# Recurrent scans of a two-block transformer: weight subtractions and head norms placed elsewhere, output projection by token tile, coarse-level keys multiplied on VectorE

## The edit

- Scans: the keys of levels 5 and 6 are multiplied by VectorE, right behind the queries, instead of by GpSimd. GpSimd waits until VectorE has multiplied all queries of the first group before it prepares the second group.
- The first projection weight subtraction is cut in four quarters, one behind each level and direction of levels 2 and 3 of the first scan; its copy on ScalarE comes at level 1. The second and third follow the end of the first scan, and were inside the second; the fourth follows the second scan, on both engines.
- The norms of the first group are cut in four pieces of two heads, at levels 2 and 3 of the second scan, and were one piece at level 1; the transposes and splits behind them come after the last level, and were at levels 4 and 5.
- The projection goes by token tile: each tile's transpose is followed by the first head group's share of column half 1, and the last four sums go tile by tile. The residual adds and the norms follow that order.
- The FFN's first weight unit of this layer lands in a free piece of the arena, and its high and low parts are made before the residual adds. The transposes ahead of a split go by token tile instead of by column quarter, in all layers.

```diff
--- before.py
+++ after.py
...
+        def up_raw(l, j, s):
+
+            return region(2048, UNIT) if (l, j) == (1, 0) else ring[:, s, :]
+
         def plan_ffn(l, T):
...
             for j in range(FC // 2):
-                stream(("up", l, j), (lambda s: ring_col(s, 0, 256), colblock(w, j * 256, 256)),
-                       (lambda s: ring_col(s, 256, 256), colblock(w, FF + j * 256, 256)))
+                stream(("up", l, j), *[(lambda s, l=l, j=j, g=g: up_raw(l, j, s).rearrange("p (k n) -> p k n", k=KC)
+                                        [:, :, 256 * g:256 * g + 256], colblock(w, FF * g + j * 256, 256))
+                                       for g in range(2)])
                 for i in range(2):
...
                     add(("st", b, n - 2), "act")
-                elif n < 6 and b:
-                    add(("turn", "o1", n - 4, 0), "dve")
+            if b:
+                for t in XS:
+                    add(("turn", "o1", t, 0), "dve")
             for t in XS:
...
             col_unit(("wo1", b), a["hgrn_w_out"][0], b * 512)
-            for t in XS:
+        for t in XS:
+            for b in range(2):
                 add(("wo1", b, t), "dve")
...
             s = [x for x in order if (x < RING - 1 or not narrow) and x not in held][0]
-            s = {("wo0", 0): 0, ("wo0", 1): RING - 1}.get(key, s)
+            s = {("wo0", 0): 0, ("wo0", 1): RING - 1, ("up", 1, 0): RING - 1}.get(key, s)
             order.remove(s)
...
         q_grown, k_grown, pool_step = sem("queries_grown"), sem("keys_grown"), sem("pool_step")
+        coarse_k_grown = sem("coarse_keys_grown")
         kd_turned, lb_ready, exp_lb = (
...
             s = slot_of[unit_no[("up", l, fc // 2)]]
-            raw = ring[:, s, :].rearrange("p (k g i c) -> p k g i c", k=KC, g=2, i=2)[:, :, g, fc % 2, :]
+            raw = up_raw(l, fc // 2, s).rearrange("p (k g i c) -> p k g i c", k=KC, g=2, i=2)[:, :, g, fc % 2, :]
             w = w_split[fc % 2]
...
-                for n in range(NL):
+                for n in range(MASKED):
                     h = LEVELS[n]
...
             pool.wait_ge(psum_ready, group[unit_end[HG_UNITS[-1]]] + 1)
+            pool.wait_ge(q_grown, 2 * (NL + 1))
             diagonal_keys(1)
...
-                await_next(xn_ready, 2)
-                for q in range(4):
-                    key = ("pair", tag, v, q)
-                    ps = bank(key)
-                    for c in range(2):
-                        k = 2 * q + c
-                        for t in range(2 * v, 2 * v + 2):
+                for t in range(2 * v, 2 * v + 2):
+                    await_next(xn_ready)
+                    for q in range(4):
+                        key = ("pair", tag, v, q)
+                        ps = bank(key) if t % 2 == 0 else PS[group[key] % BANKS]
+                        for c in range(2):
+                            k = 2 * q + c
                             m = mm(ps[:, c * SEQ + t % 2 * P:c * SEQ + t % 2 * P + P], xr[:, t, k * P:(k + 1) * P],
                                    diag[:, t, :], True, True)
-                    close(m, key)
+                        if t % 2:
+                            close(m, key)
...
                     await_next(q_grown)
-                    await_next(k_grown)
+                    await_next(coarse_k_grown if n > MASKED else k_grown)
                 key = ("lev", b, n, d)
...
                         context_state(b, n - 2)
-                    elif n < 6 and b:
+                if b:
+                    for t in XS:
                         await_next(o_ready)
-                        turn_o1(0, n - 4)
+                        turn_o1(0, t)
                 await_next(q_grown, 2)
...
             pe.wait_ge(o1_low_ready, 2)
-            for b in range(2):
-                for t in XS:
-                    wo1_chunks(b, t, range(KC // 2))
+            for t in XS:
+                wo1_chunks(0, t, range(KC // 2))
             for t in XS:
...
                 turn_o1(1, t)
-            pe.wait_ge(o1_low_ready, 4)
-            for b in range(2):
-                for t in XS:
+                wo1_chunks(1, t, range(KC // 2))
+            for t in XS:
+                pe.wait_ge(o1_low_ready, 3 + t)
+                for b in range(2):
                     close(wo1_chunks(b, t, range(KC // 2, KC)), ("wo1", b, t))
...
-            def square_sum(t):
+            def square_sum(t, squares=xn[:, 1, :]):
                 await_next(res_ready)
-                do(act.activation(xn[:, 1, :], xr[:, t, :], ACT.Square, accum_out=stat[:, t:t + 1]))
+                do(act.activation(squares, xr[:, t, :], ACT.Square, accum_out=stat[:, t:t + 1]))
                 do(act.activation(stat[:, t:t + 1], stat[:, t:t + 1], ACT.Sqrt, bias=C("eps6")[:, 0:1], scale=1.0 / D),
...
                     weights_high(l, 0)
-                square_sum(0)
-                square_sum(1)
                 if l:
...
                     weights_high(l, 1)
+                for t in XS:
+                    square_sum(t, region(0, D) if l else xn[:, 1, :])
+                if l:
                     await_next(coef_ready)
...
                 else:
-                    pe_past(("wo1", 0, XT - 1))
-                raw = ring[:, s, :].rearrange("p (k g i c) -> p k g i c", k=KC, g=2, i=2)
+                    pe_past(("turn", "o1", XT - 1, 1))
+                raw = up_raw(l, fc // 2, s).rearrange("p (k g i c) -> p k g i c", k=KC, g=2, i=2)
                 for g in range(2):
...
                     pe_past(("lev", 1, NL, 0))
+                elif j:
+                    act.wait_ge(q_grown, 2 * (NL + 1))
+                    act.wait_ge(coarse_k_grown, 2 * (NL - MASKED))
                 do(act.activation(wo1_half(b, z), ring_col(s, 256 * z, 256), ACT.Copy), wo1_high_ready)
...
                         take_state(b, n - 2)
-                    elif n < 6 and b:
-                        take_turned_o1(0, n - 4)
-                    if b == 0 and n == 3:
+                    if b == 0 and n == 1:
                         wo1_part(0)
-                    if b and n == 1:
-                        wo1_part(1)
-                    if b and n == 2:
-                        wo1_part(2)
-            wo1_part(3)
+                if b:
+                    for t in XS:
+                        take_turned_o1(0, t)
+                    wo1_part(3)
+                else:
+                    wo1_part(1)
+                    wo1_part(2)
             for t in XS:
...
                 coefs(1, 1)
-                for b in range(2):
-                    for t in XS:
-                        add_tile("wo1", b, t, GATE[(1, 0)])
-                inverse_norm(0)
-                inverse_norm(1)
                 weights_low(1, 0)
                 weights_low(1, 1)
+                for t in XS:
+                    add_tile("wo1", 0, t, GATE[(1, 0)])
+                    if t:
+                        inverse_norm(0)
+                    add_tile("wo1", 1, t, GATE[(1, 0)])
+                inverse_norm(1)
                 split_pair(("f", 1), 0, 1, 1, hT_high, hT_low, x_high, x_low)
...
                 do(TT(late, late, seen.broadcast_to((P, 4, SEQ // (2 * h), h)), ALU.mult), q_grown)
+                if MASKED <= n < NL:
+                    late, early = late_early(decay(d, b, n), 1, d)
+                    seen = late_early(rks[d, b][:, :, 0:SEQ], h, d)[1]
+                    do(TT(seen, seen, late.broadcast_to((P, 4, SEQ // (2 * h), h)), ALU.mult), coarse_k_grown)
...
-            def normed(b):
+            def head_scales(b):
...
                 do(dve.reciprocal(v, v))
-                for t in XS:
-                    v = take(("ro", b, t)) if b else ro[:, t, :]
-                    s = F if b else dve_step
-                    for i in range(4):
-                        cut, at = slice((4 * b + i) * P, (4 * b + i + 1) * P), t * 8 + 4 * b + i
-                        do(STT(out=ro[:, t, cut], in0=v[:, i * P:(i + 1) * P], scalar=stat[:, at:at + 1],
-                               in1=rg[:, t, cut], op0=ALU.mult, op1=ALU.mult), s if i == 3 else dve_step)
+
+            def normed(b, t, heads):
+
+                v = take(("ro", b, t)) if b else ro[:, t, :]
+                for i in heads:
+                    cut, at = slice((4 * b + i) * P, (4 * b + i + 1) * P), t * 8 + 4 * b + i
+                    do(STT(out=ro[:, t, cut], in0=v[:, i * P:(i + 1) * P], scalar=stat[:, at:at + 1],
+                           in1=rg[:, t, cut], op0=ALU.mult, op1=ALU.mult), F if b and i == 3 else dve_step)
+                if heads[-1] == 3:
                     signal(o_ready)
...
-            def wo1_rest(j):
+            def wo1_rest(j, quarters=range(4)):
                 b, z = WO1_HALVES[j]
                 s = slot_of[unit_no["wo1", b]]
-                await_next(wo1_high_ready)
-                do(TT(hw_low[:, s, :, 256 * z:256 * z + 256], ring_col(s, 256 * z, 256),
```

(39 more changed lines are left out.)

## What the kernel has to compute

```python
def chunk_scan(q, k, g, v, s0, need_out):
    '''S_t = diag(exp(g_t)) S_{t-1} + k_t v_t^T, o_t = S_t^T q_t.'''
...
    ox_f, _ = chunk_scan(qx, kxf, gxf, vx, sc_f, True)
    ox_b, _ = chunk_scan(flip(qx), flip(kxb), flip(gxb), flip(vx), sc_b, True)

    def readout(o, gate, h):
        o = rms_norm(o, o_gain).astype(h.dtype) * jax.nn.silu(gate).reshape(o.shape)
        return o.reshape(h.shape[0], h.shape[1], D_MODEL) @ w_out

    yx = readout(ox_f + flip(ox_b), gx, hx)
...
def conv_glu(h, w_up, conv_w, conv_b, w_down):
    gate, val = jnp.split(h @ w_up, 2, axis=-1)
    return (jax.nn.silu(dwconv3(gate, conv_w, conv_b)) * val) @ w_down
...
        x = x + g1 * yx
        hx2 = rms_norm(x, norm2_g[layer]) * (1.0 + sc2) + sh2
        x = x + g2 * conv_glu(hx2, ffn_w_up[layer], ffn_conv_w[layer], ffn_conv_b[layer], ffn_w_down[layer])
```

## Where the time went without the edit

| | |
|---|---|
| median of 3 runs | 2485.72 us (2480.47 to 2489.22) |
| profiled execution: its time | 2479.97 us |
| profiled execution: span, first to last instruction | 2478.1 us |
| TensorE (PE) busy | 2311.1 us, 93% |
| VectorE (DVE) busy | 935.6 us, 38% |
| ScalarE (ACT) busy | 761.8 us, 31% |
| GpSimd (POOL) busy | 79.2 us, 3% |
| mean granted TensorE clock | 0.979 |
| chain that ended last | PE 71%, DMA 16%, ACT 6%, DVE 5%, issue 1% |

### Its profile

One profiled execution on the slowest core, in us unless ns is written; L12 is line 12 of the kernel. 1 busy time (PEld: TensorE's weight loads), 2 busy tenths in 40 slices (PEclk: granted clock), 3 DMA queues, 4 the chain that ended last, 5 costly groups with the idle time before them and its releaser, 6 DMA issues.

```text
span 2478.1 us, 32289 instructions
## 1 busy us (share of the span) xinstructions
PE 2311.1 (93%) x13342; PEld 1523.5 (61%) x13342; DVE 935.6 (38%) x1545; ACT 761.8 (31%) x1137; POOL 79.2 (3%) x68
## 2 busy tenths in 40 slices
PE   5989889999999998899999889999999999999997
PEld 4944677786787898789889786333333333333332
DVE  5466453444242546666554766111111111111112
ACT  4367442333143422255444762111111111111101
POOL 0000000000000224200000000000000000000000
PEclk9999999999999997999999999999999999999999
DMA  9287045322221330055455155999999999999996
GB/s 341 69 294 222 29 143 180 108 97 102 85 102 68 104 119 17 1 170 193 182 196 195 52 141 232 427 428 428 428 429 429 428 428 429 428 428 429 429 428 296
DMA packets 142483, 603.14 MB, mean 243 GB/s; under 512 B 6720, under 2 KB 52032, under 8 KB 117664
## 3 DMA queue, kind: packets, MB, share of 16 engines
q1 hardware_dynamic: 142368, 601.52, 61.9%
HBM read 600.44 MB, written 1.05 MB: 243 GB/s over the span
## 4 chain that ended last, share of the span: by engine, by line
PE 71%; DMA 16%; ACT 6%; DVE 5%; issue 1%; SPq 0%; ACTq 0%; DVEq 0%
PE bank L1042 70%; DMA arena<-in_w_up 8%; DMA ring<-in_w_up 6%; DMA ring<-in_ada_w 1%; ACT arena L2007 1%; ACT w_high L2201 1%; ACT modp L1782 1%; ACT arena L2361 0%; DVE arena L2791 0%; ACT wide_p L2258 0%; ACT w_split L1848 0%; PE bank L1267 0%; PE bank L1684 0%; ACT arena L2270 0%; DVE hw_low L2740 0%
## 5 line engine op out<-in xcount | busy, mean ns | idle before, releaser
L1042 PE MATMUL bank<-arena 128*64 128x512 f32 (+7 forms) x2256 | 444.1, 512 | 46.7 <-ACTq L781 29.2
L1042 PE MATMUL bank<-hT_high,w_split 128*128 128x512 f32 (+1 forms) x1408 | 348.1, 338 | 2.4 <-DVE hT_low L2432 2.2
L1042 PEld LDWEIGHTS bank<-arena 128*64 128x64 f32 (+2 forms) x2256 | 175.2, 157 | 276.2 <-issue 193.4
L1042 PE MATMUL bank<-ring,arena 128*64 128x512 f32 (+1 forms) x1248 | 301.6, 598 | 22.2 <-ACT arena L2361 11.8
L1042 PEld LDWEIGHTS bank<-hT_high,w_split 128*128 128x128 f32 x1408 | 243.2, 191 | 31.5 <-issue 3.6
L1042 PE MATMUL bank<-hT_low,w_split 128*128 128x512 f32 (+1 forms) x704 | 237.1, 337 | 0.0
L1042 PEld LDWEIGHTS bank<-ring,arena 128*64 128x64 f32 (+1 forms) x1248 | 100.4, 141 | 208.4 <-issue 181.6
L3094 DVE TENSOR_SCALAR arena<-bank 128x512 f32<-128x512 f32 x32 | 22.1, 692 | 543.9 <-PE bank L1042 543.6
L1042 PE MATMUL bank<-freed_w,arena 128*64 128x512 f32 x768 | 170.8, 595 | 6.2 <-ACT arena L2361 5.5
L1042 PEld LDWEIGHTS bank<-hT_low,w_split 128*128 128x128 f32 x704 | 134.4, 191 | 14.3 <-issue 1.0
L1042 PEld LDWEIGHTS bank<-freed_w,arena 128*64 128x64 f32 x768 | 53.2, 137 | 116.7 <-issue 102.5
(11 more groups left out here) (408 smaller groups left out, 3961.4 us busy)
## 6 DMA issues: line engine op xcount, KB each, us to landing
ring<-in_ada_w SPq DMA_DIRECT2D x24, 2048.0 KB, 8.3
ring<-in_w_gate SPq DMA_DIRECT2D x24, 2048.0 KB, 27.8
arena<-in_w_up SPq DMA_DIRECT2D x24, 2048.0 KB, 29.9
ring<-in_w_down SPq DMA_DIRECT2D x24, 2048.0 KB, 29.5
arena<-in_w_down SPq DMA_DIRECT2D x24, 2048.0 KB, 31.3
ring<-in_w_up SPq DMA_DIRECT2D x24, 2048.0 KB, 27.2
arena<-in_w_gate SPq DMA_DIRECT2D x24, 2048.0 KB, 27.7
ring<-in_ffn_w_up SPq DMA_DIRECT2D x44, 1024.0 KB, 7.7
```

What stands on the lines that cost most here:

```text
L1042: return pe.matmul(o, l, r, start=start, stop=stop)
```

## Measured

New time over old: 0.984, so faster.

| | before | after |
|---|---|---|
| median | 2485.64 us (2480.47 to 2489.22, 4 runs) | 2445.35 us (2444.45 to 2447.24, 4 runs) |
| span of the profiled execution | 2478.1 us | 2443.5 us |
| TensorE busy | 2311.1 us | 2297.0 us |
| mean granted clock | 0.979 | 0.983 |
| chain that ended last | PE 71%, DMA 16% | PE 75%, DMA 12% |

The ratio is 0.984, with a 95% interval of 0.9822 to 0.9859: 40 us faster, where 26 were forecast. The range's lower end was 2449 us.

A forecast was written before the change was run, and what follows sets the result against it. TensorE sets the time, held up by VectorE where the change acts; 5 + 7 + 4 + 5 + 2 + 5 = 28 us, less 2 us for VectorE's doubled coarse-level work, gave 2460 us, range 2449 to 2473.

The forecast's parts named there:

- shift whole: Expert stage behind the changed part: it streams weights, starts when that part ends, so should move as a whole.
- the gap ahead of level 5: First scan: 2.31 us weight subtraction leaves TensorE still until 952.51; hidden in quarters behind levels 2 and 3, about 5 us.
- the clock behind it: First scan: 72 coarse matmuls take 15.74 us at clock 0.59; most at 2.4 GHz without the gap, 7 us.
- the last query products: First scan: 2.72 us beside GpSimd's work, 0.69 in a quiet moment; two, with GpSimd held back, give 4 us.
- VectorE's added work: Coarse levels: 2 us taken off the gain for VectorE's doubled work.
- norms in pieces and subtractions moved out: Second scan: 4.85 us norm block cut in pieces, two weight subtractions put under the first readout, 5 us.
- the tile order: Projection and FFN start: working by tile hides one split latency, 2 us.
- the FFN's weights: FFN start: four weight subtractions, 5.00 us after the last residual add, come earlier, and tile 0's norm too: 5 us.

## Looking back

### Why the prediction was too small

**Outcome.** The change made the kernel 40.3 us faster, ratio 0.984 (0.9822 to 0.9859); forecast were 26 us. More than half of the gain lies in the two recurrent scans and the readout between them (12.8, 8.0 and 2.4 us in the profiled executions), and their main cause is one: TensorE no longer stands still behind a long VectorE job in the middle of a scan, and so it keeps its full clock. With the first weight subtraction put back whole at the end of level 3, its ScalarE copy with it, and nothing else, the kernel took 2460.3 us instead of 2445.4. The step of the prediction that failed lies elsewhere, in the expert stage (below): it was to shift whole, and it got 7.8 us shorter.

**First scan: right in sum, its terms mis-sized.** Forecast were 5 us for the gap ahead of level 5, 7 for the clock behind it and 4 for the last query products, less 2 for VectorE's added work: 14 us. The traces show 12.8, as 3.0, 7.3 (the added work in it) and 2.5. The forecast took the chain's stay outside TensorE, 6.5 us, for TensorE standing still; TensorE still had matmuls to run and was idle for 3.05 us. That the errors cancelled is luck; the mechanism was right. The clock was 0.59 between 948 and 968 us before and is 1.00 after; in the version with the subtraction whole TensorE was idle for 3.05 us again, ran the next 80 matmuls in 17.6 us at the 1.2 GHz level where the changed kernel takes 10.5, and lost 11.8 us by the start of the next scan. The Trainium skill, "TensorE: Matmul & The Clock Gate", section "Why this matters for your kernels", advises against idle gaps of TensorE between bursts of matmuls. This case agrees: the gap of 3.05 us was followed by the low level, and the gaps of up to 0.7 us in the changed kernel's coarse levels were not. The wait for the copy on ScalarE (2.1 us) and the subtraction (2.3 us) made the gap together; they were not tried apart.

**GpSimd: right in kind, oversized, with a clock effect left out.** The forecast took the last two query products from 2.7 us each to 0.7, and that happened, but it brought 2.5 us and not 4, as TensorE's idling there only fell from 3.4 us to 0.95. With the coarse keys back on GpSimd and GpSimd not held back, the other coarse query products took up to 1.55 us instead of 0.69 too, TensorE was idle for 4.34 us behind the last two, and the clock fell to 0.88 in the readout: the second scan ended 4.8 us later in relation to the first one's start. Held back, GpSimd's preparation of the second group lies on the chain for 11 us (966 to 977), beside 6.8 us of weight subtractions that need 4.6 alone. This costs next to nothing: TensorE runs the readout's matmuls meanwhile and is idle for 0.27 us at the end. The readout gained its 2.4 us as the clock was 1.00 in it, where before it was 0.82 from 974 to 987 us. The Trainium skill, "SBUF — State Buffer", section "SBUF: two separate sides", states that VectorE and GpSimd share one pair of ports, held exclusively for a whole instruction, also against VectorE operations with two SBUF inputs. The 0.69 us that became 1.55 beside a GpSimd product of 1.05 us agree.

**Second scan: right cause, too small.** Forecast were 5 us for norms in pieces and subtractions moved out; 8.0 came. The forecast counted VectorE's time but not the clock behind the gap, as it had for the first scan. With the norms whole again, their 4.74 us left TensorE idle for 4.75 us, the clock fell to 0.75 in the next 8, and the scan grew by 7.4 us. So the norms' place alone brings back nearly all of the gain; moving the two subtractions out was not tried alone.

**Projection and FFN start: right in size, the first part not tried.** Forecast were 2 us for the tile order and 5 for the FFN's weights; 3.1 us came between the second scan and the last split of its output, and 4.9 from there to the FFN. With the FFN's weight subtractions behind the residual adds again, the split was 3.6 to 3.8 us later: most of the second number is theirs.

**The expert stage: the step that failed.** The forecast said that the stage behind the changed part "should shift whole". Everything behind the FFN's start got 8.6 us shorter, 7.8 of it inside the experts. A second effect of the change had been overlooked: it pins one FFN weight unit to the ring's third slot, and since slots are handed out in turn, all later units moved on by one. The first expert transfer always goes to slot 1. Before, that slot belonged to the last unit of the output projection and the transfer left at 1513.0 us; now it belongs to one that ends earlier, and the transfer leaves at 1456.6, in relation to the rest some 30 us earlier. The second transfer, which waits for the third slot, leaves 7.8 us earlier in relation to the rest, and this lead is what was gained. The last part of the stage is paced by the weight stream (58.7 us per pair of experts against 56.6 by TensorE), so a stream with a lead keeps TensorE as the pacer for longer: three pairs more at 2.1 us each, and 1.4 us in a fourth. In the changed kernel with the slots alone put back, both transfers left late and this stage took 7.9 us more; in the kernel before with the slots alone rotated, with no scan touched, it took 8.1 us less. The second of these could not be told from the time (ratio 0.9987, 0.9974 to 1.0), because the edit costs a wait elsewhere; it is read from the trace.

**Sum.** The parts around the scans gave 31.2 us against 26 forecast, and what lies behind them 8.6 against 0. The second is the larger part of the miss. The recurrent layer's input projection, ahead of the scans, lost 1.1 us in every trace with the changed order of transposes, which the forecast did not look for and whose cause was not tried.

**Open.** The subtraction with its copy, GpSimd's part, the norms and the FFN weights each were tried by themselves in one direction, the slots in both. The versions of the scans lost another 2 to 3 us behind 1338 us that was not followed up. What the projection's tile order gave was not tried alone, nor whether the effects add up exactly. The division of the traces rests on one execution each.

### What to carry to other kernels

A VectorE job of a few microseconds between two steps of a ping-pong with TensorE costs TensorE the part of its length that no other matmuls cover (here 3.05 us), and then the clock behind the gap (here 7.2 us more); cut it in pieces no longer than the slack of one step (here 0.7 us pieces in steps of 1.8 us or more), and price both when you predict. Read the idle time on TensorE's own timeline; the time that a chain of waits spends on other engines is more. Where a later stage is paced by a weight stream, ask of every edit what it does to the first transfers of that stream: which buffer each goes to, who owned that last, and when it ends. Slots handed out in turn carry a one-unit edit through to the end of the program.

### What the runs showed that was not expected

- A lead of about 8 us in the weight stream was paid out hundreds of microseconds later, in steps of 2.1 us between about 1836 and 2042 us of the span, while the transfers ran at 428 to 429 GB/s in both kernels.
- The same VectorE product of two 128x512 operands took 0.69 us at its shortest, 1.55 us started together with a GpSimd product of 1.05 us, and 2.7 us beside GpSimd products of 2.8 us each.
- A gap of 3.05 us in TensorE's work ahead of 80 small matmuls raised them from 10.5 us to 17.6, waits included.
- With the same code ahead of it, the first scan began between 932.7 and 936.7 us in six executions. One profile of each kernel doesn't settle a difference of 5 us there; the interval of 35.5 against 36.6 us, the same in all traces of either code, does settle 1.1.
